# Gelu values kept in DRAM with 368 instead of 384 columns, ones written once

## The diff under test

The buffers `g_buf` and the blocks in `g_dram` have 368 columns instead of 384. The load of a group of `g_dram` no longer writes one run of 1536 values to each partition but four of 368 values, with gaps of 16 columns between them. The two small ScalarE instructions that wrote ones into `g_buf` are gone; one ScalarE instruction between the passes, after the loads of the first two groups were issued, writes ones into the 16 last columns of all eight blocks of both group buffers. VectorE waits for it once, before its first block from a group. The sizes of all matmuls and VectorE products stay.

```diff
-        g_buf = at("g_buf", rD + 8 * K, [2, ND])
+        g_buf = at("g_buf", rD + 8 * K, [2, NU])
...
-        few_dram = g_dram[:, (EB - RES) * ND:(EB - RES) * ND + FEW_J]
+        few_dram = g_dram[:, (EB - RES) * NU:(EB - RES) * NU + FEW_J]
...
                     act.wait_ge(split_lo, n_units - 1)
-                    act.activation(g_buf[:, b % 2, NU:ND], ones[:, 0:FEW], ACT.Copy)
-                act.activation(g_buf[:, b % 2, 0:NU], ps[:, b % 2, 0:NU], ACT.Gelu).then_inc(gelu_done, 1)
+                act.activation(g_buf[:, b % 2, :], ps[:, b % 2, 0:NU], ACT.Gelu).then_inc(gelu_done, 1)
                 act.wait_ge(gelu_done, b + 1)
-                act.dma_start(g_dram[:, b * ND:(b + 1) * ND], g_buf[:, b % 2, :]).then_inc(g_out[b % 2], 16)
+                act.dma_start(g_dram[:, b * NU:(b + 1) * NU], g_buf[:, b % 2, :]).then_inc(g_out[b % 2], 16)
...
                 buf = g % BUFS
-                act.dma_start(grp_g[:, buf, :, :].rearrange("p k n -> p (k n)"),
-                              g_dram[:, g * GRP * ND:(g + 1) * GRP * ND]).then_inc(grp_in[buf], 16)
+                act.dma_start(grp_g[:, buf, :, 0:NU],
+                              g_dram[:, g * GRP * NU:(g + 1) * GRP * NU].rearrange("p (k n) -> p k n", k=GRP),
+                              ).then_inc(grp_in[buf], 16)
...
             load_group(0)
             load_group(1)
+            act.activation(grp_g[:, :, :, NU:ND].rearrange("p u k n -> p (u k) n"),
+                           ones[:, 0:FEW].unsqueeze(1).broadcast_to([P, BUFS * GRP, FEW]), ACT.Copy).then_inc(sp_gelu, 1)
             for b in range(EB):
...
                 else:
+                    if v == RES:
+                        dve.wait_ge(sp_gelu, 2)
                     if k == 0:
...
                 if b == MIX_V:
-                    dve.wait_ge(sp_gelu, 2)
+                    dve.wait_ge(sp_gelu, 3)
```

## What the kernel has to compute

```python
def _peer(h, w_q, keys1, keys2, u, v):
    ...                                  # product keys: ids and softmax weights, 128 picks per token
    def block(args):
        hx, idx, w = args
        ue = jnp.take(u, idx, axis=0)
        act = jnp.einsum('td,tkd->tk', hx, ue).astype(jnp.float32)
        coef = (w * jax.nn.gelu(act, approximate=False)).astype(h.dtype)
        ve = jnp.take(v, idx, axis=0)
        return jnp.einsum('tk,tkd->td', coef, ve)
    out = lax.map(block, (hb, idb, wb))
    return out.reshape(b, n, d).astype(h.dtype)
```

## Where the time went without the edit

| what | before |
|---|---|
| median of three runs | 1489.5 us |
| span of the profiled execution | 1485.6 us |
| TensorE busy in it | 1456.9 us (98%) |
| VectorE busy | 1273.9 us (86%) |
| ScalarE busy | 578.5 us (39%) |
| GpSimd busy | 489.8 us (33%) |
| DMA | 423.58 MB, 160552 packets, mean 285 GB/s |
| chain that ended last | TensorE 80%, VectorE 17%, DMA 1% |

### Profiler output for the unedited kernel

One profiled execution on the slowest core, in us unless ns is written; L12 is line 12 of the kernel. 1 busy time (PEld: TensorE's weight loads), 2 busy tenths in 40 slices (PEclk: granted clock), 3 DMA queues, 4 the chain that ended last, 5 costly groups with the idle time before them and its releaser, 6 DMA issues.

```text
span 1485.6 us, 22151 instructions
## 1 busy us (share of the span) xinstructions
PE 1456.9 (98%) x8175; PEld 1287.2 (87%) x8175; DVE 1273.9 (86%) x2537; ACT 578.5 (39%) x877; POOL 489.8 (33%) x389
## 2 busy tenths in 40 slices
PE   8999999999999997999999999999999999999998
PEld 4888878788999997999999999988888888888886
DVE  5797778676899998899999977798888989898986
ACT  4422334522333333444544533343333333333333
POOL 0220100010678885444434433322232323232310
PEclk9999999999999998999999999999999999999999
DMA  9862423233469985799999989998999999999993
GB/s 376 314 245 86 151 78 114 71 87 141 151 220 326 302 283 179 268 337 373 377 386 372 329 298 407 382 396 313 364 349 374 350 359 361 359 347 362 359 333 128
DMA packets 160552, 423.58 MB, mean 285 GB/s; under 512 B 16480, under 2 KB 65376, under 8 KB 160480
## 3 DMA queue, kind: packets, MB, share of 16 engines
q1 hardware_dynamic: 76224, 195.53, 36.5%
q0 software_dynamic: 44352, 161.50, 29.7%
q10 hardware_dynamic: 39904, 65.69, 12.6%
HBM read 377.30 MB, written 45.36 MB: 284 GB/s over the span
## 4 chain that ended last, share of the span: by engine, by line
PE 80%; DVE 17%; issue 1%; ACT 1%; DMA 1%; POOL 0%; SPq 0%; ACTq 0%; DVEq 0%
PE ps L1867 25%; PE ps L1869 24%; PE ps L1868 24%; PE ps L2275 3%; DVE rows L1625 2%; DVE ps L1657 1%; DVE ps L1661 1%; DVE picks L1663 1%; PE ps L2213 1%; DMA ada_w<-w_ada 1%; DVE tv L1583 1%; DVE tv L1586 1%; DVE ti L1587 1%; DVE ti L1584 1%; DVE s_all L1585 1%
## 5 line engine op out<-in xcount | busy, mean ns | idle before, releaser
L1867 PE MATMUL ps<-hT_hi,ws_hi 128*128 128x368 f32 (+1 forms) x976 | 336.9, 345 | 4.4 <-POOL ws_lo L711 3.2
L1868 PE MATMUL ps<-hT_lo,ws_hi 128*128 128x368 f32 (+1 forms) x976 | 331.1, 339 | 0.0
L1869 PE MATMUL ps<-hT_hi,ws_lo 128*128 128x368 f32 (+1 forms) x976 | 331.0, 339 | 0.0
L1867 PE MATMUL ps<-vs_hi,coef_hi 128*128 128x512 f32 x768 | 298.9, 389 | 1.9 <-DVE coef_lo L1826 1.9
L1869 PE MATMUL ps<-vs_hi,coef_lo 128*128 128x512 f32 x768 | 298.8, 389 | 0.0
L1868 PE MATMUL ps<-vs_lo,coef_hi 128*128 128x512 f32 x768 | 298.8, 389 | 0.0
L1068 ACT ACTIVATE vs_hi<-blk_raw 128x1024 fp32r<-128x1024 f32 x128 | 135.6, 1059 | 282.7 <-PE ps L1869 279.7
L726 POOL DMA_INDIRECT rows<-v_nat,ids x128 | 135.0, 1054 | 324.3 <-DVE ps L1771 293.8
L726 POOL DMA_INDIRECT rows<-u_nat,ids x128 | 161.9, 1265 | 219.0 <-DVE sp_act L1625 191.9
L1823 DVE TENSOR_TENSOR vs_lo<-blk_raw,vs_hi 128x1024 fp32r<-128x1024 f32 x128 | 156.6, 1223 | 61.7 <-ACT vs_hi L1068 61.2
L1012 ACT ACTIVATE ws_hi<-blk_raw 128x1024 fp32r<-128x1024 f32 x102 | 108.1, 1060 | 234.5 <-PE ps L1869 215.3
(11 more groups left out here) (343 smaller groups left out, 2284.2 us busy)
## 6 DMA issues: line engine op xcount, KB each, us to landing
blk_raw<-u_t SPq DMA_DIRECT2D x128, 512.0 KB
blk_raw<-v_nat SPq DMA_DIRECT2D x128, 512.0 KB
g_dram<-g_buf ACTq DMA_DIRECT2D x124, 192.0 KB
grp_g<-g_dram ACTq DMA_DIRECT2D x31, 768.0 KB
w_dram<-w_stage SPq DMA_DIRECT2D x32, 512.0 KB
grp_w<-w_dram ACTq DMA_DIRECT2D x31, 512.0 KB
part_w<-w_ada POOLq DMA_DIRECT2D x24, 512.0 KB, 5.9
raw<-w_in SPq DMA_DIRECT2D x20, 512.0 KB, 6.0
```

Of the source, the lines that this page charges most:

```text
L1867: pe.matmul(o, lh, rh, start=start, stop=False, skip_group_check=True)
L1868: pe.matmul(o, lh, rl, start=False, stop=False, skip_group_check=True)
L1869: return pe.matmul(o, ll, rh, start=False, stop=stop, skip_group_check=True)
```

## A guess before measuring

TensorE was taken to bound both passes; about 0.2 us saved on the path and hidden additions summed to 0 to within 1 us, giving 1489.3 us, range 1484 to 1496, with 0.86 for within 0.5%.

## On the chip

The kernel needs nearly the same time, 0.31% more.

The changed kernel takes 1494.12 us, the median of 15 runs (1490.74 to 1498.11), against 1489.16 us for the kernel before (15 runs). The ratio is 1.0031, with a 95% interval of 1.0019 to 1.0042: slower by about 4.6 us. The profiled executions have spans of 1492.5 and 1485.6 us.

What follows compares the result with a forecast made beforehand.

Steps and rivals of the forecast that it cites:

- what the removed bytes are worth: Stored-block and group transfers: about 2 MB less, 5 to 6 us of DMA time, of which about 0.2 us on the path.
- both should stay hidden: Second pass and turn: near 12,000 more pieces and one small ScalarE instruction, a few tenths of a us, cost no time.
- the slack at the turn: Between the passes: the added ScalarE instruction fits while TensorE has its first v block, 36 matmuls, ahead.
- The other two arguments: Second pass: groups are asked for near 19 us before use, and ScalarE idles more than half the time.
- TensorE's wait of 1.9 us at the turn: Between the passes: TensorE's one wait in the second pass, 1.9 us, taken as a wait for the coefficients.
- The strongest way to the other side: Second pass: shorter pieces slow the full DMA stream, 0.4 us per 31 groups, 1502 us; slower by over 0.5%: 0.09.

## Looking back

### Why the prediction was wrong

**The main cause.** Cutting a group's load of stored Gelu values into four runs per partition made the loads at the turn between the passes block ScalarE while it issued them. The third and fourth of four back-to-back issues took 5.02 us together in place of 1.82 us, the fourth alone 4.47 us in place of 0.84 us. The rounding of the second block of v stood behind them, so TensorE was idle for 5.05 us in place of 1.87 us, and the clock was lower when it restarted (0.74 of full speed granted over 6 us, in place of 1.00). That is 3.18 us of idle and 1.47 us more behind it, 4.65 us, against a measured slowdown of 0.31% (0.19 to 0.42%), about 4.6 us. That the two agree so closely is in part luck: in a second profile of the changed kernel the issues took 4.01 us and the same stretch was 3.9 us longer than before. The cause was shown from both sides. With the first two of 31 loads made whole again in the changed kernel, the time was 1488.0 us, ratio 0.9989 (0.9977 to 1.0001) to the kernel before. With only the first two loads cut into four pieces in the kernel before, it was 1493.74 us, ratio 1.0028 (1.0014 to 1.0043). Both leave eight blocks with Gelu values out of place; the matmuls and the bytes stay.

**Right: what the removed bytes are worth.** The prediction said that 2 MB less traffic would not reach the end, since TensorE bounds both passes. That held. In the stretch from 1100 to 1300 us TensorE was busy for 200 us with 884 matmuls, before and after, and from the first stored Gelu block to the turn it was 568.3 us before and 568.5 us after. (The transfers are spread over some 1050 us, from 387.5 to about 1433 us, and not over 800; nothing rests on that.)

**Wrong: "both should stay hidden".** The prediction counted the added pieces correctly (near 12,000; the page shows 11,904). It argued that groups are asked for 19 us before use, that at the turn TensorE still has its first v block (36 matmuls) ahead while ScalarE has slack, and that ScalarE idles more than half the time, and it concluded 0 to 1 us. The failed step is the slack at the turn. A block of v has 18 matmuls (2304 for 128 blocks), not 36, so the first one lasts 4.1 us and not 8.2 us. TensorE had finished it and was waiting before ScalarE's rounding had reached it through VectorE, already in the kernel before. There was no slack there, and the time to issue the loads, which the sum put at nothing, lay on the path: all of the added 3.20 us, but for 0.02 us, came back as idle of TensorE.

The other two arguments are about the average and about when data lands. The data did land in time: the list of waits has none for a group's load, before or after. What was late was the engine that issued. ScalarE's next instruction starts 0.05 to 0.4 us after the end of the fourth issue in all seven profiles that have four in a row, and the busy time of the page doesn't count issues, so an engine that is 39% busy can be blocked without it. In the body of the second pass the two loads of a group take 0.37 and 0.61 us to issue (medians, after), and ScalarE waits for TensorE ahead of a rounding for 2.4 us on average (283.7 us, 118 times), so they fit in. Only at the turn do four follow one another, with the rounding that TensorE needs next right behind.

**The time was inside the range all the same.** 1494.12 us lies between 1484 and 1496 us, and within 0.5% of the time before. The range came from the spread of the runs before, not from this mechanism, so that is no support for the argument.

**The sign was in the trace of before.** TensorE's wait of 1.9 us at the turn was read as a fixed cost. Followed back one step, it was ScalarE, idle 2.50 us with "issue" as the reason (it waited for nothing that the profile shows), behind two issues of 0.98 and 0.84 us where the pair before them took 0.33 and 0.45 us. In the body the same two kinds of load took 0.33 us and 0.45 to 0.69 us to issue, so the row of four was already slow with whole loads. With the second group's load moved behind the rounding of the third block of v, the same load took 0.37 and 0.55 us to issue, TensorE's wait at the turn was gone altogether, and the changed kernel took 1490.3 us, ratio 0.9995 (0.998 to 1.001).

**The strongest way to the other side was half right.** It was that shorter pieces slow the stream of loads, 0.4 us in each of 31 groups, 1502 us. The pieces were the cause, but once and by blocking the issuer, not 31 times: with 29 of the 31 loads still in four runs the kernel took 1488.0 us. The write of ones by ScalarE wasn't it either: it stands in the trace behind an idle time of 5.49 us, caused by the issues ahead of it, yet took 0.31 us itself, and it was still there in the run of 1488.0 us.

**The clock term was missing.** No step of the sum had it. After 1.87 us and 1.48 us of idle the granted clock stayed at 1.00; after 2.86 to 5.66 us of idle it was 0.50 to 0.74 of full speed over the next 6 us, where 0.50 is 1.2 GHz. A stall was thus charged more than its length: 1.5 us on top of 3.18 us in the changed kernel. The lowest clock didn't follow the longest idle (0.50 after 4.38 us, 0.60 after 5.66 us).

**Pieces and issue times.** The Trainium skill's page "DMA: Bandwidth & Descriptors", section "Why a DMA increments its semaphore by 16 and not by 1", says that one descriptor moves one contiguous run. The trace, which counts packets, agrees: four runs per partition in place of one gave 11,904 more of them. The Trainium skill's same page, section "Issuing engines are not separate DMA queues", says that the sequencer's time to initiate a DMA is usually small relative to the DMA itself. That held in the body (0.37 us against 8.4 us to landing, medians) and not at the turn, where an issue took 4.47 us.

**Left open.** What holds the fourth issue wasn't shown, nor why it varies. Eight pieces per partition in the first two loads gave 5.43 us for the third and fourth issue, four gave 2.70 to 5.02 us in four profiles, one gave 1.58 and 1.82 us. So more pieces block longer, but not in proportion, and the same kernel varies by 1.5 us. It wasn't an issue of another engine: in the changed kernel SyncE issued nothing between 956.95 and 966.65 us, and GpSimd's only gather there ended at 959.89 us, while the fourth issue lasted from 959.60 to 964.07 us. The runs that cut the loads in the kernel before also read them in another order, and no run separates that from the number of pieces.

### What to carry to other kernels

Look at DMA issues as instructions of the engine that makes them: list their durations at the places where several stand in a row, and see what stands behind them in that engine's program. Here a transfer cut into more runs cost time there, though bytes fell and the data had plenty of time. Where the bounding engine already waits once, even for 1.9 us, the engine ahead of that wait has no slack, whatever its average; count the work that covers it from the trace. Where a row of loads is needed at a turn, put between them whatever the bounding engine needs next.

### What the runs showed of the hardware that was not expected

- An issue of the same 512 KB load on ScalarE's queue took from 0.45 us to 4.47 us: at most 0.75 us in the body, and more as the last of four in a row. In two executions of one kernel that last one took 2.01 and 3.58 us.
- GpSimd's gather at the turn waited 10.1 us in the changed kernel and 6.9 us before, with "issue" as the reason. In all eight profiles this wait is TensorE's idle at the turn plus 5.0 to 5.1 us, so it follows the stall and isn't one of its own.
- Between executions of the same kernel some microseconds come and go in the first pass. After the load of the kept weights at about 905 us, stores of Gelu values on the same queue land late, and TensorE then waits for the buffer: 3.66 us in the profile with the second load moved, 3.0 us in that with the first two loads whole, 0.7 to 1.4 us in the three with cut loads in the kernel before, and nothing in those of before, of after and of after again:

```profile
923.01 0.48 ACT L1026 ACTIVATE g_buf<-ps 128x368 f32<-128x368 f32 x1 [5.88 <-DMA g_dram<-g_buf]
...
923.63 0.41 PE L1872 MATMUL ps<-hT_hi,ws_hi 128*128 128x368 f32 x1 [3.66 <-ACT g_buf L1026]
```

These are lines of the timeline of the changed kernel with the second load later. ScalarE's wait for the same buffer was 0.2 us in the profile before: one profile doesn't bound it.
